# A hybrid decoder block with a mixture of experts: x handed over by features, norm factors applied later, and a re-planned weight ring, buffer plan and last expert group

## The diff under test

x also comes from the host laid out by features, with the first norm's gain, and is split at once without its row factors; the transposes ahead of the first product are gone. The row factors (the inverse root mean squares) are taken later from the token layout: values, pooling input and gates are scaled by them as they leave PSUM, indexer keys and attention keys are multiplied by a row of them, which TensorE spreads over the partitions, and the queries' factor goes into the scale of the attention logits. The front weights are laid out by the host so that each partition has 8 KB together in a 1 MB load. The ring has three slots in place of seven, and the room goes to two more homes for expert chunks, so that chunks 0 and 1 are issued behind ring loads 11 and 13, and chunk 2 ahead of load 24. The last group of four experts is written out with 2 MB chunks; for the last expert the second projection is taken by output columns, its last chunks come as two loads each, the even expert of the pair is scattered ahead of it, and the final norm and the stores are divided otherwise. The router's transposed x moves to another home.

```diff
-FRING = 7
+FRING = 3
...
+        rbc = r1[:, 6912:7168]
+        diag = r1[:, 7168:7424].rearrange("p (b t) -> p b t", b=TB)
...
+        o_early = top[0]
+        top[0] += 2 * CHUNK
...
+        xcm = at("xcm", o_gates + KD * SEQ - KD, KD + KD * SEQ)
+        mcol, xc = xcm[:, 0:KD], xcm[:, KD:].rearrange("p (k t) -> p k t", k=KD)
...
-        first = [o_masks, o_bias + 3 * CHUNK, o_bias, o_gates, o_bias + CHUNK, o_bias + 2 * CHUNK,
-                 o_split, o_split + CHUNK, o_hT, o_xs]
-        assert len(first) == PLACES and o_masks + SLOT == o3 and o_xs + SLOT == o1 and FRING == 7
+        first = [o_early, o_early + CHUNK, o_masks, o_gates, o_bias, o_bias + CHUNK, o_split, o_split + CHUNK, o_hT, o_xs]
+        assert len(first) == PLACES and o_masks + SLOT == o3 and o_xs + SLOT == o1 and o_early == o_bias + 2 * CHUNK
...
-        order = [c % PLACES for c in range(4 * PLACES)] + [1, 5, 2, 4, 3, 6, 7, 8]
-        assert len(order) == END
+        order = [c % PLACES for c in range(END - 2 * QUADS)] + [0, 1, 4, 5, 3, 6, 7, 8]
...
+            def load(use, src, n):
+                if use >= FRING:
+                    sp.wait_ge(low_ready, 2 * (use - FRING) + 2)
+                sp.dma_start(ring[:, use % FRING, 0:n], src).then_inc(ring_loaded[use % FRING], 16)
...
+            for i in range(2):
+                part = slice(i * (KD + 4 * SEQ), KD + 4 * (i + 1) * SEQ)
+                sp.dma_start(xcm[:, part], x_cols[:, part]).then_inc(xc_loaded[i], 16)
+                load(i, w_idx[i, :, :], 4 * N_IDX)
+            sp.dma_start(cst, consts[:, 0:K_BAND]).then_inc(cst_loaded, 16)
+            sp.dma_start(hot, bucket_hot).then_inc(table_loaded, 16)
+            sp.dma_start(table, rel_bias).then_inc(table_loaded, 16)
             for b in range(TB):
...
+            for use in range(2, N_PIECES // 2):
+                if use == 24:
+                    sp.wait_ge(hmax_ready, 2 * NH)
+                    sp.wait_ge(piece_used, P_BA)
+                    chunk(0, 2, place[2], chunk_loaded[2])
+                load(use, w_front[use - 2, :, :], SLOT)
+                if use in (11, 13):
+                    c = (use - 11) // 2
+                    chunk(0, c, place[c], chunk_loaded[c])
 
             former_use = (
-                ((hmax_ready, 2 * NH), (piece_used, P_BA)),
-                ((low_ready, 42),),
-                ((logit_read, NH), (low_ready, 44)),
                 ((merged, 4),),
-                ((low_ready, 48),),
+                ((logit_read, NH), (low_ready, 50)),
                 ((low_ready, 52),),
+                ((piece_used, N_PIECES - 2),),
                 ((piece_used, N_PIECES),),
                 ((piece_used, N_PIECES),),
-                ((parts_done, 1),),
                 ((gather_done, 1),),
             )
...
+            for c in range(GROUP * CHUNKS):
+                e, j, i = NE - GROUP + c // CHUNKS, c % CHUNKS, halves[c % (2 * QUADS)][0]
+                former = 2 * (c - 2 * QUADS + 1) if c >= 2 * QUADS else 4 * (c // 2 - QUADS + 1)
+                sp.wait_ge(chunks_used, (NE - GROUP) * STEPS + former)
+                if e < NE - 1 or j < CHUNKS - 3:
+                    chunk(e, j, place[i], chunk_loaded[i])
+                elif j == CHUNKS - 2:
+                    sp.dma_start(place[i], w2_last[0, :, :]).then_inc(chunk_loaded[i], 16)
+                else:
+                    src, loaded = (w12[e, j // 2, :, CHUNK:], tail_loaded[0]) if j == CHUNKS - 3 else (w2_last[1, :, :], tail_loaded[1])
+                    sp.dma_start(place[i][:, 0:SLOT], src[:, 0:SLOT]).then_inc(chunk_loaded[i], 16)
+                    sp.dma_start(place[i][:, SLOT:CHUNK], src[:, SLOT:CHUNK]).then_inc(loaded, 16)
...
+            def x_high(n):
+                if n % 2 == 0:
+                    a.wait_ge(xc_loaded[n // 2], 16)
+                for k in (2 * n, 2 * n + 1):
+                    ins = nc.scalar.activation(hTh[:, k, :], xc[:, k, :], ACT.Copy, scale=mcol[:, k:k + 1])
+                ins.then_inc(tp_high, 1)
...
+            def x_low(n):
+                v.wait_ge(tp_high, n + 1)
+                for k in (2 * n, 2 * n + 1):
+                    ins = nc.vector.scalar_tensor_tensor(out=hTl[:, k, :], in0=xc[:, k, :], scalar=mcol[:, k:k + 1],
+                                                         in1=hTh[:, k, :].bitcast(f32), op0=ALU.mult, op1=ALU.subtract)
+                ins.then_inc(tp_low, 1)
+            def keys_indexed():
+                v.wait_ge(piece_used, P_Q)
+                v.wait_ge(rbc_ready, 1)
+                for half in (slice(0, DI), slice(DI, 2 * DI)):
+                    nc.vector.tensor_tensor(kiT[half, :], bank[5][0:DI, 0:SEQ], rbc[half, :], ALU.mult).then_inc(kiT_ready, 1)
+            def keys_out():
+                v.wait_ge(piece_used, P_V)
+                for b in range(2):
+                    nc.vector.tensor_tensor(kT[:, 2 * b:2 * b + 2, :], bank[2 + b][:, :].rearrange("p (b t) -> p b t", b=2),
+                                            rbc.unsqueeze(1).to_broadcast([P, 2, SEQ]), ALU.mult).then_inc(k_evac, 1)
...
+                                                         scalar=rs8[:, b:b + 1], in1=bias[:, h, c0:c0 + n],
...
-            for b in range(TB):
-                v.wait_ge(x_loaded[b], 16)
-                square_sum(0, b, 2 * b + 2)
-                inverse(0, b)
-                nc.vector.tensor_scalar(hs[:, b, :], xs[:, b, :], rstd[:, b:b + 1], None, ALU.mult).then_inc(h_ready, 1)
             for n in range(N_PIECES):
+                if n < P_Q:
+                    x_low(n)
                 low(n)
-                if n == 1:
-                    normed_low()
-                elif n == 3:
+                if n == P_Q - 1:
                     v.wait_ge(skew_done, 1)
                     nc.vector.tensor_copy(skew, bank[6][0:NH, 0:SEQ]).then_inc(skew_ready, 1)
-                elif n == P_Q + 4:
+                    for b in range(TB):
+                        square_sum(0, b, 2 * b + 2)
+                    v.wait_ge(cst_loaded, 16)
+                    for b in range(TB):
+                        inverse(0, b)
+                        nc.vector.tensor_scalar(diag[:, b, :], ident, rstd[:, b:b + 1], None, ALU.mult).then_inc(diag_ready, 1)
+                    nc.vector.tensor_scalar(rs8, rstd, float(DH ** -0.5), None, ALU.mult).then_inc(rs8_ready, 1)
+                    v.wait_ge(rs8_ready, 1)
+                elif n == P_Q + 1:
+                    v.wait_ge(rbc_done, 1)
+                    nc.vector.tensor_copy(rbc, bank[7][:, 0:SEQ]).then_inc(rbc_ready, 1)
+                elif n == P_Q + 3:
+                    keys_indexed()
+                elif n == 15:
+                    keys_out()
...
-            transposes(hs, (0, 1), lambda b, c: (h_ready, b + 1))
             for n in range(N_PIECES):
+                if n == P_Q:
+                    for b in range(TB):
+                        pe.wait_ge(diag_ready, b + 1)
+                        ins = mm(bank[7][:, b * P:(b + 1) * P], ones, diag[:, b, :], start=True, stop=True)
+                    ins.then_inc(rbc_done, 1)
...
+            def scatter_even(experts):
+                pe.wait_ge(y_low, 2 * experts)
+                for b in range(TB):
+                    t = slice(b * P, (b + 1) * P)
+                    for c in range(2):
+                        three(YSUM[2 * b + c][:, :], gTh[lo, t], gTl[lo, t], ysh[lo, c, :], ysl[c][lo, :], False, True)
+            def last_expert():
+                u = NE - 1
+                for k in range(KD):
+                    w = loaded_step(0, GROUPS - 1, GROUP - 1, k)
+                    if k == KD - 1:
+                        pe.wait_ge(tail_loaded[0], 16)
+                    for bk, c in ((GA, 0), (UA, F)):
+                        for part, c1 in ((lo, c), (hi, c + HALF)):
+                            ins = mm(bk[part, :], xgT[(GROUP - 1) // 2 % 2][:, k, hi], w[:, c1:c1 + HALF],
+                                     start=False, stop=k == KD - 1)
+                    ins.then_inc(chunks_used, 1)
+                scatter_even(u)
+                pe.wait_ge(act_ready, u + 1)
+                for c in range(4):
+                    ins = nc.tensor.transpose(GA[:, c * P:(c + 1) * P], act[:, c * P:(c + 1) * P], ident)
+                ins.then_inc(actT_done, 1)
+                pe.wait_ge(actT_ready, u + 1)
+                for c, bk in enumerate((UA, YT)):
+                    for k in range(0, KD, 2):
+                        if k % 4 == 0:
+                            w = loaded_step(0, GROUPS - 1, GROUP - 1, KD + 2 * c + k // 4).rearrange("p (k n) -> p k n", k=4)
+                        if c and k == KD // 2:
+                            pe.wait_ge(tail_loaded[1], 16)
+                        for part, kk in ((lo, k), (hi, k + 1)):
+                            a_k = actT[:, (kk % 4) * P + (kk // 4) * SLOTS:(kk % 4) * P + (kk // 4 + 1) * SLOTS]
```

(151 more changed lines are left out.)

291 lines of the change are left out of this document (125 added, 166 removed).

## The computation

```python
h = rmsnorm(x, mix_norm[l])
z = h @ w_in[l]
z_pool, z_q, z_k, z_v, z_qi, z_ki, z_wi, z_gate = jnp.split(z, offsets, axis=-1)
y_pool = pool_mixer(z_pool, pool_w[l], pool_scale[l]) @ w_branch_pool[l]
y_attn = dsa_attention(q, k, v, qi, z_ki, z_wi, rel_bias) @ w_branch_attn[l]
gates = jax.nn.sigmoid(z_gate.astype(jnp.float32)).reshape(b, s, N_BRANCHES, D_MODEL)
merged = gates[:, :, 0] * y_pool + gates[:, :, 1] * y_attn
x = x + merged.astype(x.dtype) @ w_out[l]
h2 = rmsnorm(x, ffn_norm[l])
x = x + moe(h2, w_router[l], b_router[l], w1[l], b1[l], w2[l], b2[l])
return rmsnorm(x, final_norm)
# moe, for each of 32 experts e (4 chosen per token, weights in combine):
gu = hf @ w1[e] + b1[e]                       # 1024 -> 2048
act = g_ * jax.nn.sigmoid(SWIGLU_ALPHA * g_) * (u_ + 1.0)   # both halves clamped first
out = out + combine[:, e:e + 1] * (act @ w2[e] + b2[e])     # 1024 -> 1024
```

## Baseline

| what | value |
|---|---|
| median of three runs | 1116.76 us (1115.70 to 1117.56) |
| the profiled execution: its time, its span | 1116.21 us, 1114.4 us |
| busy: TensorE (PE), VectorE (DVE), ScalarE (ACT), GpSimd (POOL) | 1021.7, 301.1, 220.4, 18.2 us |
| share of the chain that ended last: PE, DMA, DVE | 63%, 32%, 2% |
| PE waiting for quads (L1291, first projection) | 39.5 us in 26 waits, the longest 2.7 us |
| HBM read, and rate over the span | 435.73 MB, 393 GB/s |
| rate in slices of 27.9 us: first six, then typical of the experts | 346, 349, 190, 151, 114, 285; 426 to 433 GB/s |

### Profiler output for the unedited kernel

One profiled execution on the slowest core, in us unless ns is written; L12 is line 12 of the kernel. 1 busy time (PEld: TensorE's weight loads), 2 busy tenths in 40 slices (PEclk: granted clock), 3 DMA queues, 4 the chain that ended last, 5 costly groups with the idle time before them and its releaser, 6 DMA issues.

```text
span 1114.4 us, 12364 instructions
## 1 busy us (share of the span) xinstructions
PE 1021.7 (92%) x5014; PEld 507.5 (46%) x5014; DVE 301.1 (27%) x682; ACT 220.4 (20%) x377; POOL 18.2 (2%) x26
## 2 busy tenths in 40 slices
PE   5999999999999999898988888898989898989896
PEld 5987776434343434343434343434343343434343
DVE  4866576221212121212121211112121211111212
ACT  5555644111111111111111111011111110111112
POOL 1200020000000000000000000000000000000000
PEclk9999999999999999999999999999999999999998
DMA  9954379999999999999999999999999999999992
GB/s 346 349 190 151 114 285 392 427 427 426 428 426 418 426 437 431 430 428 431 433 433 432 431 431 432 432 429 433 431 432 429 433 433 433 433 429 432 431 432 103
DMA packets 31407, 437.23 MB, mean 392 GB/s; under 512 B 2905, under 2 KB 4113, under 8 KB 15761
## 3 DMA queue, kind: packets, MB, share of 16 engines
q1 hardware_dynamic: 29920, 431.53, 91.9%
q0 software_dynamic: 1168, 5.01, 1.1%
q10 hardware_dynamic: 288, 0.25, 0.1%
HBM read 435.73 MB, written 2.11 MB: 393 GB/s over the span
## 4 chain that ended last, share of the span: by engine, by line
PE 63%; DMA 32%; DVE 2%; issue 1%; ACT 1%; SPq 0%; DVEq 0%; ACTq 0%
DMA quad<-in_w 31%; PE bank L1291 26%; PE bank L1334 13%; PE bank L1016 6%; PE bank L1017 5%; PE bank L1018 5%; PE bank L1250 3%; PE bank L1207 1%; DMA ring<-in_w_in 1%; PE bank L1317 1%; PE bank L1300 0%; ACT r L616 0%; PE bank L1308 0%; PE bank L1006 0%; ACT r L637 0%
## 5 line engine op out<-in xcount | busy, mean ns | idle before, releaser
L1291 PE MATMUL bank<-quad,r 128*64 128x512 f32 x1536 | 348.3, 609 | 39.5 <-DMA quad<-in_w 39.5
L1291 PEld LDWEIGHTS bank<-quad,r 128*64 128x64 f32 x1536 | 116.0, 140 | 257.2 <-issue 240.8
L1334 PE MATMUL bank<-quad,r 128*64 128x512 f32 x768 | 170.1, 595 | 13.5 <-issue 8.8
L957 DVE TENSOR_SCALAR r<-bank 128x512 f32<-128x512 f32 x32 | 22.1, 692 | 415.5 <-PE bank L1291 415.5
L973 DVE TENSOR_TENSOR ysl<-bank,ysh 64x512 fp32r<-64x512 f32 x64 | 44.1, 688 | 300.8 <-ACT ysh L643 299.8
L630 ACT ACTIVATE r<-r 128x512 f32<-128x512 f32 x32 | 20.2, 631 | 480.2 <-DVE r L957 480.2
L1291 PE MATMUL bank<-place,r 128*64 128x512 f32 x512 | 111.8, 594 | 1.2 <-ACT r L616 1.2
L1334 PEld LDWEIGHTS bank<-quad,r 128*64 128x64 f32 x768 | 61.3, 137 | 108.6 <-issue 108.6
L643 ACT ACTIVATE ysh<-bank 64x512 fp32r<-64x512 f32 x64 | 37.9, 592 | 232.8 <-PE bank L1334 232.0
L680 DVE TENSOR_TENSOR wl<-ring,wh 128x1024 fp32r<-128x1024 f32 (+1 forms) x52 | 64.2, 1243 | 46.3 <-ACT wh L463 45.7
L1250 PEld LDWEIGHTS bank<-r,hs 128*128 128x128 f32 x544 | 63.3, 192 | 14.4 <-issue 13.7
(11 more groups left out here) (193 smaller groups left out, 783.5 us busy)
## 6 DMA issues: line engine op xcount, KB each, us to landing
quad<-in_w SPq DMA_DIRECT2D x72, 4096.0 KB, 29.9
place<-in_w SPq DMA_DIRECT2D x48, 2048.0 KB, 16.2
ring<-in_w_in SPq DMA_DIRECT2D x16, 1024.0 KB, 13.1
ring<-in_w_out SPq DMA_DIRECT2D x4, 1024.0 KB, 4.9
ring<-in_w_branch_pool SPq DMA_DIRECT2D x2, 1024.0 KB, 5.0
ring<-in_w_branch_attn SPq DMA_DIRECT2D x2, 1024.0 KB, 4.9
ring<-in_w_in SPq DMA_DIRECT2D x2, 768.0 KB, 10.4
xs<-in_x SPq DMA_DIRECT2D x2, 512.0 KB, 5.4
```

Of the source, the lines that this page charges most:

```text
L957: nc.vector.tensor_scalar(gclip, GA[:, :], LIMIT, None, ALU.min).then_inc(gclip_ready, 1)
L1291: ins = mm(bk[part, :], xgT[i // 2 % 2][:, k, own], w[:, c1:c1 + HALF], start=False, stop=k == KD - 1)
L1334: ins = mm(YT[part, :], a_k, w[:, kk, c1:c1 + HALF], start=k == 0, stop=k == KD - 1)
```

## On the chip

New time over old: 0.9881, so faster.

The changed kernel takes 1103.51 us (median of four runs, 1103.12 to 1103.86) against 1116.80 us (median of four, 1115.70 to 1117.56): a ratio of 0.9881, 95% interval 0.9865 to 0.9897, 13.3 us less. Its profiled execution has a span of 1101.2 us (before 1114.4).

What follows compares the result with a forecast made beforehand. It took TensorE to bound the front, the weight stream the experts, and a serial chain the tail. Front 6 us plus tail 8 us, 14 us off 1116.8 us, gave 1102.5 us, between 1094 and 1110.

Steps and rivals of the forecast that it cites:

- The front: Before the experts: first product starts at 9.5 us instead of 15.58, without transposes or a norm ahead, 6 us off.
- The stream's pace: Expert weight loads: DMA stands near 430 GB/s, with 2 MB chunks priced at 433 GB/s each.
- The early chunks: Three chunks issued during the front look worth 14.5 us, but the stream mainly moves forward by the front's 6 us.
- The tail: After the last first-projection weights land: smaller pieces, part of the scatter hidden, a shorter second scatter; about 8 us off.
- The first term: Last first projection: smaller pieces leave 1.8 us of the 7.1 us of matmuls behind the last landing.
- Hiding: Last expert's activation wait: half of the scatter goes into it, adding about 1.6 us there.
- The second scatter: End of the tail: the second scatter and its eviction shrink by 4 us.
- The adverse case: Front: three-slot ring, queued chunks and VectorE's extra work starve TensorE over 15 us, giving 1121 us; chance of slower 0.05.

## Afterwards

### Why the total was right and its terms were not

The forecast was 1102.5 us, 14 us less; 1103.51 us came out, 13.3 us less. The sum held because its misses offset each other, which is luck. In what follows a chunk is a 2 MB load of expert weights, a quad one of 4 MB, and a home the part of SBUF into which a chunk is loaded.

**What made the kernel faster.** The kernel waits for expert weights, and the change made them land sooner and left less work behind the last landing; no one part does it. In the traces the last weights of the last first projection land 7.2 us sooner (1076.05 us, before 1083.21), that projection ends 2.3 us behind them where it took 7.1 (4.8 us), the last scatter with the copy ahead of it is 3.1 us shorter, and the end behind it 2.0 us longer: 13.1 us. Undone alone, the last group's small pieces cost 5.3 us, the start address of the weight buffers 5.2 us, the plan of ring and homes 2.7 us (2.1 us by the ratios to the kernel before), and the division of the final norm nothing. The front is worth 2.2 us in the traces; no run put the old front back. These sum to 15.4 us and need not sum to 13.3: each carries about 2 us of uncertainty, and what delays TensorE in one place shortens its wait in another.

**The front: 6 us forecast, 2.2 us got through.** The forecast took the first product from 15.58 to 9.5 us and carried the whole shift to the experts. The first product started at 10.90 us, since TensorE waits there for a table of constants that is loaded behind x and the index weights, while its operands were ready at 8.8 us. Of the 4.7 us gained, 1.5 us went at 27.1 us, where TensorE waited for indexer keys that VectorE must now multiply by the norm's factors, and 0.5 us for the products that spread those factors over the partitions. The front before the experts ended 2.3 us sooner (the first expert's first product at 190.50 us, before 192.77). The step that failed: a chain of several engines was shifted as a whole by the gain of its first link, though work that had been ahead of that link was put behind it. The weight stream did not move by the front's 6 us either: the tenth chunk landed 4.2 us sooner (199.5 us, before 203.7), and 1.4 of these went when the weight buffers were moved 32 bytes further on (201.0 us).

**The stream's pace: taken as fixed, and it changed.** The forecast took 433 GB/s for the stream and gave the change no part in it. The change had dropped a tile of 32 bytes, and each buffer behind it moved. With 32 bytes put back the kernel took 1108.68 us in place of 1103.51, and the steps between landings went from 4.85 to 4.91 us for 2 MB and from 9.67 to 9.72 us for 4 MB. The kernel before with its buffers 32 bytes earlier took 4.8 us less (2.3 to 7.3), with the fast steps. Half a per cent is small, but the stream runs almost without a break from the tenth chunk to the last weights (DMA share 1.00 from 400 to 960 us), and from the ninth expert on TensorE waits for it again and again (26 waits before, 18 after). In the change this is one deleted line, that of the tile, and the diff as shown leaves it out. The Trainium skill's page "DMA: Bandwidth & Descriptors", section "How a descriptor splits into AXI transactions", bears on it: it says that a descriptor is cut into transactions of 256 bytes, and that one which does not start at a multiple of 256 bytes fetches unused bytes with its first one. It says this of what is read, and here the address that is written moved; the traces agree in direction, a multiple of 256 bytes being the faster start by 0.5% per quad. Only this one shift was run, so the mechanism is not shown, and whether 64 or 128 bytes would do is open.

**The early chunks: rightly held to be worth little, but the plan is worth 2.7 us by another way.** The forecast said that chunks issued in the middle of the front would be paid back, as 2 MB of front weights move behind the third chunk and the fourth still waits for the merged activations. With seven slots and no early chunks the tenth chunk landed at 199.25 us, against 199.53 us: paid back in full. (With three slots and the two chunks issued late it landed at 205.6 us, and the kernel took 6.0 us more.) What it missed is the other end of the plan, the order of the homes where chunks give way to quads: with the old order put into the changed kernel the DMA stood for 2.4 us at 340 to 360 us, waiting for TensorE, and with the new one it does not. In the kernel before, whose stream ran less far ahead, that window had no such wait (DMA share 1.00): the new order keeps what the other parts gain.

**The tail: 8 us forecast, 5.1 us measured.** The forecast's terms were 5.3 us for smaller pieces (1.8 of 7.1 us of matmuls behind the last landing of first-projection weights), less 1.6 us for the half of the scatter that goes into the activation, and 4 us off the second scatter: 7.7 us, taken as 8. The first term came out nearly: the last piece landed 2.3 us before the projection's end, though TensorE was held by an earlier 2 MB piece (1071.2 us), and the later ones were in time. With the last group in 4 MB quads that projection ended 4.4 us later and the kernel took 1108.76 us. Hiding cost nothing: the stretch kept its 4.3 us with 3.0 us of scatter in it. The second scatter with its eviction (the copy out of PSUM ahead of it) lost 3.1 us (6.74 to 3.65 us), not 4, and about 1.5 us of this was the clock: in the kernel before this scatter ran mostly at 0.5 of the granted clock and took 4.6 us, and in the run with the old last group the same twelve products took 3.1 us at 1.00.

The step that failed is the end: 2.0 us came back that the forecast did not count. From the last scatter to the end it took 7.9 us, before 5.9, with the first store issued 1.8 us after that scatter and not with it. With the old norm and stores put back the first store came 0.6 us after it, the stretch took 7.4 us, and the kernel 1103.51 us as well. So the new way of dividing norm and stores is not the main cause; what is stays open.

The clock came in once more. With the last group in quads TensorE waited 2.68 and 2.58 us, and each time the granted clock then stood at 0.5 (1.2 GHz) for 3.4 us, which made 32 matmuls take 8.78 us in place of 7.09. With 2 MB pieces no wait there passed 1.3 us and the clock stayed at 1.00. The end of the kernel felt little of it, about 0.6 us by the landings. The Trainium skill's page "TensorE: Matmul & The Clock Gate", section "HAM oscillation — how this bites in real kernels", tells of a kernel whose waits for DMA between bursts of matmuls make the next burst start at the lower clock; the traces agree in part, as these two waits did so, and a wait of 2.64 us in the kernel before (until 1054.19 us) did not.

**The adverse case did not come.** Three ring slots never starved TensorE: 20.00 of 20 us busy from 40 to 60 us, with VectorE at 18.86, and no wait for a front weight anywhere. The 1121 us given for this case also do not follow from its 15 us, which on top of 1102.5 make 1117.5.

### What to carry to other kernels

Where a transfer stream sets the pace, look at where its buffers start: a small tile added or dropped ahead of them in SBUF that is laid out by hand shifts them all, and here 32 bytes were worth as much as a rewritten last group. Carry a gain at the head of a pipeline of several engines only as far as the next place where they meet, and ask what work was moved to there. At the end of a stream the size of the last pieces sets how much work is left behind the last landing (2.3 us of matmuls in place of 7.1). Before a stretch is priced from a trace, read the granted clock in it: the scatter that was to shrink had run at half of it.

### What the runs showed of the hardware

- The start address of a 16 or 32 KB run per partition changes the pace of a saturated stream: 9.72 us per 4 MB at 32 bytes past a multiple of 256 bytes, 9.67 us at the multiple; 431 against 433 GB/s over 560 us.
- TensorE's granted clock stood at 0.5 for 3.4 us behind single waits of 2.58 and 2.68 us in the run with the old last group, and 32 matmuls then took 8.78 us in place of 7.09; behind a wait of 2.64 us in the kernel before (until 1054.19 us) it stayed at 1.00.
- Four stores of 256 KB each took 5.5 to 5.7 us from the first one's issue to the last one's landing, in both kernels (1108.45 to 1113.96 us, and 1095.17 to 1100.84 us), with the operands of the last one ready 3.2 us and 0.8 us after the first issue. In the six other runs they took 4.5 to 6.4 us.
